# One fp32 matmul per weight product in place of three fp32r passes, in a two-layer mixer and expert kernel

## What was changed

One fp32 matmul per product.

The three passes become one matmul on fp32 operands. The rounding and remainder work and its buffers are gone; ScalarE and VectorE share the remaining copies of the inputs. TensorE waits for the load itself. With the freed memory the raw ring keeps its seven slots, the mixing stream gets five raw tiles in place of three, and the tiles of the pool and embedding stages get places outside the ring, so that the first units of the next stage are loaded while the stage before still works. In the mixing stage some of the attention and mLSTM work changes its order.

```diff
-    X_B, HID_B = 2 * KD * SEQ * 4, 3 * T * FC * 4
+    X_B, HID_B = KD * SEQ * 4, 2 * T * FC * 4
...
-    w_lo = [place(f"w_lo{s}", (P, UNIT), F32R, offset=in_ring(s * UNIT_B)) for s in range(RING)]
-    w_hi = [place(f"w_hi{s}", (P, QUARTER), F32R, offset=ring_hi + s * QUARTER * 4) for s in range(HI_RING)]
+    tile_at = [arena] + [arena + (RING + 0.5) * UNIT_B + n * TILE_B for n in range(3)]
...
-    MIX_RAW, MIX_SPLIT = 3, 3
+    MIX_RAW = 5
...
         def by_channel(self, e, n, bank):
 
-            wh, wl = self.parts(n, KD)
+            w = self.weights(n)
+            self.ready(e, n)
             for j in range(2):
                 for k in range(KD):
-                    if j == 0 and k % 4 == 0:
-                        self.half_ready(e, n, k // 4)
-                    ch = slice(j * P, (j + 1) * P)
-                    ins = three_passes(e, ps[:, bank, j * SEQ:(j + 1) * SEQ], wh[:, k, ch], wl[:, k, ch],
-                                       x_hi[:, k, :], x_lo[:, k, :], k == 0, k == KD - 1)
+                    ins = e.matmul(ps[:, bank, j * SEQ:(j + 1) * SEQ], w[:, k, j * P:(j + 1) * P], x[:, k, :],
+                                   start=(k == 0), stop=(k == KD - 1))
             ins.then_inc(self.used.sem, 1)
 
-    def three_passes(e, dst, xh, xl, wh, wl, first, last):
-
-        e.matmul(dst, xh, wh, start=first, stop=False)
-        e.matmul(dst, xh, wl, start=False, stop=False)
-        return e.matmul(dst, xl, wh, start=False, stop=last)
...
-        def split_hi(self, e, i, n, q):
...
-        def split_lo(self, e, i, n, q):
...
-        def product(self, e, i, n, targets, between={}, ended=None):
+        def product(self, e, i, n, targets, between=lambda: None, ended=None):
 
             kind, c = UNITS[n]
-            for q in range(QUARTERS):
-                e.wait_ge(self.lo_made.sem, self.lo_made.at(self.through(i, n, q)))
-                wh, wl = self.hi_slot(n, q), w_lo[n % RING]
+            s = self.landed[n % RING]
+            e.wait_ge(s.sem, s.at(i * (16 * N_UNITS // RING) + 16 * (n // RING + 1)))
+            if kind == "D":
+                w = raw[n % RING][:, :].rearrange("p (j n) -> p j n", j=4)
                 for m in range(2):
...
+                    for number, (bank, turned) in enumerate(targets):
+                        for j in range(4):
+                            ins = e.matmul(ps[:, bank + m, :], turned[:, j, :], w[:, j, m * 512:(m + 1) * 512],
+                                           start=(c == 0 and j == 0), stop=(c == LAST_CHUNK and j == 3))
...
+            else:
+                w = raw[n % RING][:, :].rearrange("p (k n) -> p k n", k=KD)
+                for k in range(KD):
+                    for bank, rows in targets:
+                        ins = e.matmul(ps[:, bank, :], rows[:, k, :], w[:, k, :], start=(k == 0), stop=(k == KD - 1))
+                    if k == KD // 2 - 1:
+                        between()
+            ins.then_inc(self.used.sem, 1)
...
+            ffn.sync(e, RING + 3, N_UNITS)
+            for n in range(RING):
+                ffn.used(e, N_UNITS - RING + n)
+                moe.ring.load(e, 0, [n])
```

More of the change, by code:

```diff
@@ L59 @@
 RING = 7
[L60 to L63, removed]
+assert N_UNITS % RING == 0
 class Signal:
@@ L172, in build @@
     y = place("y", (P, T, D), offset=y_at)
-    X_B, HID_B = 2 * KD * SEQ * 4, 3 * T * FC * 4
[L177 to L181, removed]
+    X_B, HID_B = KD * SEQ * 4, 2 * T * FC * 4
+    SMALL_B = X_B + KD * SEQ * 4
+    ffn_small = region(SMALL_B + HID_B + 3 * D * 4)
+    put = inside(ffn_small, SMALL_B + HID_B + 3 * D * 4)
+    x = put("x", (P, KD, SEQ))
+    p_at = put.next()
+    hid_at = ffn_small + SMALL_B
+    put = inside(hid_at, HID_B + 3 * D * 4)
     hid = [put(f"hid{t}", (P, FC)) for t in range(T)]
-    hidT_hi = [put(f"hidT_hi{t}", (P, 4, P), F32R) for t in range(T)]
-    hidT_lo = [put(f"hidT_lo{t}", (P, 4, P), F32R) for t in range(T)]
+    hidT = [put(f"hidT{t}", (P, 4, P)) for t in range(T)]
+    rows_in = put("rows_in", (P, D))
     slot_out = put("slot_out", (P, D))
-    experts_at = ffn_small + X_B + HID_B + D * 4
+    experts_at = put.next()
     rows_1_at = region(T * D * 4)
@@ L330, in load, with landings, ready @@
                 e.dma_start(dst, src).then_inc(self.landed[n % self.n_raw].sem, 16)
[L332 to L350, removed]
+        def landings(self, n):
+            return 16 * sum(self.dmas.get(m, 1) for m in range(n % self.n_raw, n + 1, self.n_raw))
+        def ready(self, e, n):
+            s = self.landed[n % self.n_raw]
+            e.wait_ge(s.sem, s.at(self.landings(n)))
         def over(self, units):
@@ L483, in mixer_sync @@
             load_mix_unit(e, n)
-        entry.load(e)
+            if n == BQ + 1:
+                dense.load(e, 0, [0, 1])
+        entry.sync(e)
     def mixer_gpsimd(e):
@@ L1118, in wait_added, with load_p, load @@
             e.wait_ge(self.added.sem, self.added.at(n))
-        def after_unit(self, e, n):
-            e.wait_ge(self.ring.used.sem, self.ring.used.at(self.ring.through(self.i, n)))
-        def load(self, e):
+        def load_p(self, e):
             e.dma_start(self.p_in[:, :, :], a["p"][self.layer, 0].rearrange("(t p) n -> p t n", p=P)).then_inc(self.s["p_loaded"].sem, 16)
-            for n in range(self.N_W):
-                self.after_unit(e, self.RAW_AFTER[n])
+        def load(self, e, units):
+            for n in units:
                 if n == 0:
@@ L1166, in gate @@
                 self.wait(e, "rstd", 1)
-            self.used(e, b + 2)
+            by_half = b == 3 and self.layer == 1
             for t in range(T):
-                ins = e.activation(self.sg[:, b, t, :], ps[:, XT_BANKS[b], t * 256:(t + 1) * 256], ACT.Sigmoid, scale=stat[:, 4 + t:5 + t])
-            ins.then_inc(self.s["gate_sig"].sem, 1)
-        def scalar(self, e, done):
-            if done:
-                self.x_to_hi(e)
-                for n in range(done, self.N_W):
-                    self.split_hi(e, n)
-                self.token_rms(e)
-            else:
-                self.split_hi(e, 0)
-                self.p_to_hi(e)
-                self.x_to_hi(e)
-                self.split_hi(e, 1)
-                self.token_rms(e)
-                self.split_hi(e, 2)
-                self.split_hi(e, 3)
@@ L1208, in vector @@
-        def vector(self, e, done):
-            link = linker(e, "dve_step")
-            if not done:
-                self.ws.make_lo(e, 0)
-                self.p_to_lo(e)
-            self.x_to_lo(e)
-            for n in range(max(done, 1), self.N_W):
-                self.ws.make_lo(e, n)
-                if n == max(done, 1):
-                    self.wait(e, "rms", 1)
-                    e.reciprocal(stat[:, 4:6], stat[:, 2:4]).then_inc(self.s["rstd"].sem, 1)
-            link.end()
+                if by_half and t == 0:
+                    self.wait(e, "half", 1)
+                else:
+                    self.used(e, b + 2)
@@ new lines, in gate, with scalar @@
+                ins = e.activation(self.sg[:, b, t, :], ps[:, self.gate_banks(b)[t], t * 256:(t + 1) * 256], ACT.Sigmoid, scale=stat[:, 4 + t:5 + t])
+                if by_half and t == 0:
+                    ins.then_inc(self.s["gate_sig"].sem, 1)
+            ins.then_inc(self.s["gate_sig"].sem, 1)
+        def scalar(self, e):
+            for b in (0, 2):
+                self.wait(e, "y_T", b + 1)
+                for k in (2 * b, 2 * b + 1):
+                    ins = e.activation(x[:, k, :], ps[:, XT_BANKS[b], (k % 2) * SEQ:(k % 2 + 1) * SEQ], ACT.Copy,
+                                       scale=gains[:, self.row + k:self.row + k + 1])
+                ins.then_inc(self.s["yT_hi"].sem, 1)
+            self.token_rms(e)
@@ new lines, in vector @@
+        def vector(self, e):
+            for b in (1, 3):
+                self.wait(e, "y_T", b + 1)
+                for k in (2 * b, 2 * b + 1):
+                    ins = e.tensor_scalar(x[:, k, :], ps[:, XT_BANKS[b], (k % 2) * SEQ:(k % 2 + 1) * SEQ],
+                                          gains[:, self.row + k:self.row + k + 1], None, ALU.mult)
+                ins.then_inc(self.s["yT_lo"].sem, 1)
+            self.wait(e, "rms", 1)
+            e.reciprocal(stat[:, 4:6], stat[:, 2:4]).then_inc(self.s["rstd"].sem, 1)
@@ L1221, in gated @@
         def gated(self, e, b):
             link = linker(e, "dve_step")
+            c = slice(b * 256, (b + 1) * 256)
+            emb = ps[:, EMB_BANKS[0][b // 2]:EMB_BANKS[1][b // 2] + 1:2, (b % 2) * 256:(b % 2 + 1) * 256]
+            if b == 3 and self.layer == 1:
+                for t in range(T):
+                    self.wait(e, "gate_sig", b + t + 1)
+                    link(e.tensor_tensor(self.sg[:, b, t, :], self.sg[:, b, t, :], emb[:, t, :], ALU.mult))
+                    e.tensor_tensor(h[:, t, c], h[:, t, c], self.sg[:, b, t, :], ALU.add).then_inc(self.s["embedded"].sem, 1)
+                link.end()
```

(210 more changed lines are left out.)

536 lines of the change are left out of this document (161 added, 375 removed).

## The computation

```python
# x: 256 tokens x 1024, float32; two layers
for i in range(2):
    y = rmsnorm(h, norm_mix[i])
    if i == 0:
        h = h + even_mixer(y, w_in, ..., w_out)   # y @ w_in (1024 x 3280), mLSTM and sparse attention, @ w_out (1024 x 1024)
        y = rmsnorm(h, norm_ffn[i])
        h = h + (silu(y @ wg) * (y @ wu)) @ wd    # 1024 x 3584, 3584 x 1024
    else:
        h = h + pool_mixer(y, w_pool, scale)
        y = rmsnorm(h, norm_ffn[i])
        h = h + moe(y, ...)                       # 8 experts, each wg, wu, wd as above, 2 of 8 per token
    gate = sigmoid(rmsnorm(h, norm_ple[i]) @ w_ple_gate[i])   # 1024 x 1024
    h = h + (p[i] @ w_ple[i]) * gate                          # 256 x 1024
```

## Where the time went without the edit

| | before |
|---|---|
| median of 3 runs (lowest to highest) | 1462.4 us (1461.13 to 1462.82) |
| the profiled execution's own time; its span | 1461.0 us; 1459.5 us |
| PE busy, matmuls | 1419.1 us (97%), 7109 |
| PEld busy | 1200.8 us (82%) |
| DVE busy; of it the remainders of the ring (L1330) | 1181.3 us (81%); 909.1 us |
| ACT busy; of it the rounding of the ring (L1324) | 1050.3 us (72%); 790.3 us |
| DMA | 454.74 MB, mean 312 GB/s |
| mean granted TensorE clock | 0.993 |
| chain that ended last, by engine | PE 90%, DVE 7%, issue 1%, ACT 1% |
| of it DVE mix_lo L350 | 1% |

### Profiler output for the unedited kernel

How to read it: one execution, slowest core, us unless ns; L and a number is a source line. 1 busy time by engine, 2 the same in 40 slices (tenths; PEclk the granted TensorE clock), 3 DMA queues, 4 the chain that set the end, 5 groups by cost and what they waited for, 6 DMA issues and landing times.

```text
span 1459.5 us, 20042 instructions
## 1 busy us (share of the span) xinstructions
PE 1419.1 (97%) x7109; PEld 1200.8 (82%) x7109; DVE 1181.3 (81%) x1271; ACT 1050.3 (72%) x1279; POOL 37.3 (3%) x45
## 2 busy tenths in 40 slices
PE   6997999999999999999999999999999999999988
PEld 6996988888898788888888888888888888888867
DVE  4697655555556999999999999999999999999965
ACT  5774554444466888888888888888888888788854
POOL 0000000000010100000000000000000000010000
PEclk9998999999999999999999999999999999999999
DMA  8542966677048999999999999999999999999930
GB/s 266 171 145 97 333 234 231 246 263 250 29 156 315 398 395 388 387 389 373 376 392 377 370 393 378 364 398 382 371 384 389 372 379 391 376 371 395 396 115 30
DMA packets 206661, 454.74 MB, mean 312 GB/s; under 512 B 9108, under 2 KB 38924, under 8 KB 206480
## 3 DMA queue, kind: packets, MB, share of 16 engines
q1 hardware_dynamic: 201040, 433.07, 81.2%
q0 software_dynamic: 5568, 20.97, 3.5%
HBM read 438.28 MB, written 17.31 MB: 312 GB/s over the span
## 4 chain that ended last, share of the span: by engine, by line
PE 90%; DVE 7%; issue 1%; ACT 1%; SPq 0%; DMA 0%; ACTq 0%; DVEq 0%
PE ps L395 28%; PE ps L397 28%; PE ps L396 28%; PE ps L1683 2%; DVE mix_lo L350 1%; DVE qk L794 1%; DVE isc L762 0%; DVE big L772 0%; DVE isc L748 0%; PE ps L1700 0%; PE ps L1690 0%; DVE top L761 0%; PE ps L1462 0%; PE ps L1994 0%; PE ps L2002 0%
## 5 line engine op out<-in xcount | busy, mean ns | idle before, releaser
L1330 DVE TENSOR_TENSOR w_lo<-raw,w_hi 128x1024 fp32r<-128x1024 f32 x756 | 909.1, 1223 | 167.1 <-ACT w_hi L1324 127.0
L1324 ACT CAST w_hi<-raw 128x1024 fp32r<-128x1024 f32 x756 | 790.3, 1053 | 280.5 <-PE ps L397 275.4
L395 PE MATMUL ps<-w_hi,x_hi 128*128 128x512 f32 x896 | 353.5, 395 | 0.1
L397 PE MATMUL ps<-w_hi,x_lo 128*128 128x512 f32 x896 | 349.1, 390 | 0.0
L396 PE MATMUL ps<-w_lo,x_hi 128*128 128x512 f32 x896 | 348.6, 389 | 0.0
L395 PE MATMUL ps<-w_hi,hidT_hi 128*128 128x512 f32 x560 | 219.4, 392 | 1.1 <-DVE hidT_lo L1444 1.1
L397 PE MATMUL ps<-w_hi,hidT_lo 128*128 128x512 f32 x560 | 218.3, 390 | 0.0
L396 PE MATMUL ps<-w_lo,hidT_hi 128*128 128x512 f32 x560 | 218.0, 389 | 0.0
L397 PEld LDWEIGHTS ps<-w_hi,x_lo 128*128 128x128 f32 x896 | 168.2, 188 | 35.8
L396 PEld LDWEIGHTS ps<-w_lo,x_hi 128*128 128x128 f32 x896 | 168.4, 188 | 33.5
L395 PEld LDWEIGHTS ps<-w_hi,x_hi 128*128 128x128 f32 x896 | 168.3, 188 | 33.5 <-issue 0.3
(11 more groups left out here) (313 smaller groups left out, 1393.6 us busy)
## 6 DMA issues: line engine op xcount, KB each, us to landing
raw<-in_w_up_m SPq DMA_DIRECT2D x56, 2048.0 KB, 8.6
raw<-in_w_gate_m SPq DMA_DIRECT2D x56, 2048.0 KB, 9.0
raw<-in_w_down_m SPq DMA_DIRECT2D x56, 2048.0 KB, 8.6
raw<-in_w_up_d SPq DMA_DIRECT2D x7, 2048.0 KB, 7.7
raw<-in_w_gate_d SPq DMA_DIRECT2D x7, 2048.0 KB, 12.6
raw<-in_w_down_d SPq DMA_DIRECT2D x7, 2048.0 KB, 9.1
mix_raw<-in_w_in_e SPq DMA_DIRECT2D x12, 1024.0 KB, 6.7
x_rows<-slot_out POOLq DMA_DIRECT2D x4, 2048.0 KB, 13.4
```

The costliest lines, as they stand in the source:

```text
L395: e.matmul(dst, xh, wh, start=first, stop=False)
L397: return e.matmul(dst, xl, wh, start=False, stop=last)
L1324: e.copy(self.hi_slot(n, q)[:, :], raw[n % RING][:, c]).then_inc(self.hi_made.sem, 1)
L1330: e.tensor_tensor(w_lo[n % RING][:, c], raw[n % RING][:, c], self.hi_slot(n, q)[:, :].bitcast(F32), ALU.subtract).then_inc(self.lo_made.se ...
```

## Expected

The prediction took TensorE to bound the dense layer and the experts, and summed 1462 + 339 (products 512 wide) + 11 (gate products) - 5 (mixing stage) - 12 (copies and loads) = 1795 us, range 1765 to 1825 us.

## Timing with the edit

Slower: a run takes 20.9% more time than it did.

With the change the kernel takes 1766.7 us (median, 1765.75 to 1766.98) against 1461.8 us before on the same chip (four executions of each): 1.2086 times as long (95% interval 1.2072 to 1.2101). The profiled execution's span is 1765.5 us where it was 1459.5 us, 306.0 us more.

What follows compares the result with a forecast made beforehand.

Steps and rivals of the forecast that it cites:

- the price of a product: Dense layer, experts and embeddings: an fp32 product 512 wide costs 0.88 us against 0.68, adding 339 us over 1,696 products.
- the gate products: 128 products 256 wide: 0.445 us each against 0.36, adding 0.085 us each, 11 us.
- two savings: Mixing stage 5 us less than before; shorter input copies and earlier loads elsewhere save perhaps 12 us.
- TensorE sets the time in the dense layer and the experts: Dense layer and experts: TensorE is busy for the whole of a 200 us stretch at full clock.
- the split work there is hidden: Dense layer and experts: VectorE and ScalarE lose most of their work, but its removal returns nothing.
- a product is two instructions: Products already on fp32 operands: line 1742 issues four and the trace shows eight matmuls, so each is two instructions.
- the mixing stage at 5 us less than before: Mixing stage: 272 products would add 23 us, but VectorE, the fuller engine, loses about 40 us of remainders; net 5 us less.
- 12 us for shorter copies and earlier loads: Shorter input copies and earlier loads around the pool stage and the last embedding stage save perhaps 12 us.
- the loads would slow with TensorE and not bound it: Weight loads, 382 GB/s beside TensorE before the change, slow with TensorE and don't bound it.
- a faster kernel: Long fp32 streams run each instruction at 0.227 us, a product 0.45 us; loads bound the kernel near 1240 us; chance 3%.

## Review

### Why the forecast of a slower kernel held, and where its sum was off

The main cause of the measured outcome is the price of a product on TensorE, which sets the time of the dense layer and of the experts. One fp32 product 512 columns wide takes 0.858 us (two matmuls of 0.429 us), three fp32r passes take 0.682 us. With nothing changed but that, in the ring alone and with all rounding, remainders and waits kept, the kernel took 1757.1 us against 1461.1 us: 295.9 us of the 304.9 us that the full change cost.

The forecast was 1795 us, with 1765 to 1825 as the range. The measured 1766.7 us lies 28 us lower and only just inside. Some of that is luck: the price of a product and of the gate products was put 42 us too high, and two savings that came out smaller, 13 us in the mixing stage and 5 us elsewhere, took back a part; with the price alone put right the sum would have been 1753 us, outside the range.

- The forecast said that TensorE sets the time in the dense layer and the experts, and that the split work there is hidden. Right. With the split work of the ring left out and the three passes kept the kernel took 1455.2 us: 892 us less work on VectorE (1181.3 to 289.1) and 773 us less on ScalarE (1050.3 to 277.5) gave 5.9 us. That kernel multiplies by seven rounded tiles in place of the loaded weights.
- It read from matmuls on fp32 operands already in the kernel that a product is two instructions, and put one 512 wide at 0.88 us. The mechanism is right, the size is the term that was off: 0.858 us. The number came from eight matmuls whose first and last starts, to a tenth, lie 3.1 us apart, 0.443 us each. The first of the eight, right after a wait of 0.77 us for ScalarE, was 76 ns longer than the others (668 against 592 ns), and the 3.1 us are rounded: all eight took 3.67 us to the end of the last, and (3.67 - 0.592 - 0.076) / 7 = 0.429 us, the rate of the long rows. So 0.20 us was added per product where 0.176 us is true, and over 1,696 products the term became 339 us in place of 299. These 40 us are more than the whole miss of 28 us. The 128 gate products, 256 wide, were put at 11 us; at 0.072 us each they are 9.
- The Trainium skill, on the page "FP8 and Floating Point Precision" in its section "TensorE Precision Notes", says that true fp32 makes four passes through the array. The time of this trace agrees with it, read as two passes in each of the two instructions: 0.858 us is 4 x 0.2145, where an fp32r pass takes 0.227 us. The Trainium skill, on the page "TensorE: Matmul & The Clock Gate" in its section "Back-to-back issue gap", gives N / 2.4 + 2.5 ns as the gap of an isolated matmul at full clock, and about 131 ns per matmul for a long stream at 512 columns. An estimate from that formula is 429.2 ns for 2 x 512 columns and 215.8 ns for 512. The trace shows 429 ns for an fp32 matmul and 227 ns for an fp32r pass, both in long streams and neither near 131 ns; there the measurement decides.
- It put the mixing stage at 5 us less than before, because VectorE was the fuller engine there and would lose about 40 us of remainders. This step failed in its sign: the stage became 7.8 us longer. It was read from 50 us of the stage (80 to 130 us: VectorE busy for 46 us, TensorE for 41.5); over the whole 166 us TensorE was the fuller one before the change, 140.7 us against 120.2. With fp32 products everywhere and the split work kept it was 11.3 us longer than with them in the ring alone, so TensorE's products came onto the path; the rest of the change took 3.7 us back. The chain of waits shows the turn: between 56 and 140 us it ran over VectorE before, its largest line the remainders with 18%; after the change it goes from one row of products on TensorE to the next up to 116 us (64 matmuls in 14.01 us at 57.24 us). The change took about 40 us of remainders from VectorE, and the longer products ask TensorE for 272 x 0.072 = 20 us more.
- It counted 12 us for shorter copies and earlier loads outside the mixing stage. Against the kernel with fp32 products everywhere and nothing else changed, the last stage is 4.9 us shorter and the three stages before it 2.4 us together: 7.3 us. Which of the copies, the loads and the missing splits gave how much was not measured one by one. That the last stage ends up as long as before (45.3 against 46.0 us) is this gain set against the 6.0 us that its own fp32 products cost.
- It said that the loads would slow with TensorE and not bound it. Right: they moved 374 GB/s in the experts before and 299 after. With one fp32r pass per product and the split work of the ring left out they moved 393 GB/s and in the experts TensorE waited for them 358.5 us; that kernel took 1303.1 us.
- It gave 3% to a faster kernel, by a long fp32 stream whose instructions run at the 0.227 us spacing of fp32r passes. That did not happen: in 96 matmuls in a row each took 0.429 us.

The terms as measured, by stages: 293.5 us in the dense layer and the experts, 7.8 in the mixing stage, 5.4 in the stretch between dense layer and experts, and 0.7 less in the last stage; 306.0 us in all between the two traces.

### What to carry to other kernels

Work that is hidden behind a full engine has next to no price: 892 us of VectorE's work were worth at most 5.9 us here. Before trading such work for an instruction on the full engine, compare the two instruction streams on that engine alone, by the time between starts. Here three passes of split operands (0.68 us) beat two fp32 instructions (0.858 us) as long as VectorE and ScalarE keep up with the splitting. Take such an interval from a long row without waits, not from eight instructions behind one. Where two engines of a stage are nearly as full, read their busy time over the whole stage and work out both after the change, since the chain can go over to the one that was loaded.

### What the runs showed that was not expected

- An fp32r pass starts every 0.227 us at 512 columns and 0.12 us at 256, 13 to 14 ns above columns / 2.4 GHz (213.3 and 106.7 ns); an fp32 matmul starts every 0.429 us and, in the shorter of its rows, 0.216 us, 2 to 3 ns above twice that. The 14 ns stayed when the split work of the ring was left out (six passes in 1.36 us), so contention with that work isn't the cause. The cause stays open.
- In the last stage of the kernel before, TensorE waited 3.32 us for the split of the embedding input, and the passes after it ran at a granted clock of 0.57 over 2.8 us: nine of them took 3.69 us in place of 2.04. With the split work of the ring left out the wait was 0.50 us and the clock stayed at 1.00. There the stage lost more than the length of the wait. But with fp32 products everywhere and all split work kept a wait of 3.39 us at the same place left the clock at 1.00, so what decides it isn't shown.
- In the kernel with one pass per product and no split work in the ring, TensorE waits up to 4.7 us for a load between units, and its granted clock is 0.77 on average over 895 us, a mix of its levels 1.2 and 2.4 GHz. The loads ran at 393 GB/s with a DMA share of 1.04 through the same stretch, so the time went with the loads.
